# A complex state scan: output products batched over four column quarters, six state buffers, scan results in PSUM

### Which function is being tuned?

```python
bu_re = jnp.einsum('gpc,blgc->blgp', bb_re, uf)
bu_im = jnp.einsum('gpc,blgc->blgp', bb_im, uf)
...
acc_re, acc_im, hz_re, hz_im = lax.associative_scan(combine, (ar, ai, bu_re, bu_im), axis=1)
...
y = (jnp.einsum('gcp,blgp->blgc', c_re.astype(f32), h_re)
     - jnp.einsum('gcp,blgp->blgc', c_im.astype(f32), h_im)
     + d_skip.astype(f32) * uf)
y = jax.nn.gelu(y).reshape(bsz, l, SSM_WIDTH)
...
return y.astype(u.dtype), h_re[:, -1], h_im[:, -1]
```

### Which lines change?

- Outputs are no longer made after each step. After steps 4k+4 and 4k+5 TensorE makes the products of the four steps 4k to 4k+3: for each of the four terms in turn, one matmul into each of the four quarters of 32 channels. Half of the 32 matmul records comes after the first of the two steps, half after the second.
- For that there are six buffers `h` (two before), and only one `ps_y`.
- The two scans write to two PSUM banks `ps_g` (an SBUF tile `g` before), and the four `h` products read them there.
- The last column of `h` is copied by ScalarE to `ends` in each step; the two subtractions and additions that make `hlast` run once, at the end, on VectorE.
- The guest has one PSUM bank and one row buffer (two before), so its second group waits for the copy of its first. `mixT` is allocated after the scan.

```diff
 class RowProduct:
-        self.pair = min(2, self.count)
+        self.pair = min(pair, self.count)
...
-            if k == 0 and g >= 2:
-                pe.wait_ge(self.row_ready, g - 1)
+            if k == 0 and g >= self.pair:
+                pe.wait_ge(self.row_ready, g - self.pair + 1)
...
 def ssm_scan(nc, kept, hlast, ident, guest):
+    NH = 6
...
-        g = st.sb("g", [P, 2, SEQ])
-        h = [st.sb(f"h{b}", [P, 4, SEQ]) for b in range(2)]
+        h = [st.sb(f"h{b}", [P, 4, SEQ]) for b in range(NH)]
+        ends = st.sb("ends", [P, 4, ST])
...
-        ps_y = [st.ps(f"ps_y{b}", [P, 512]) for b in range(2)]
+        ps_g = [st.ps(f"ps_g{e}", [P, 512]) for e in range(2)]
+        ps_y = st.ps("ps_y", [P, 512])
...
-            def outputs(j):
-                pe.wait_ge(h_ready, j + 1)
-                k, q = divmod(j, 4)
-                if q == 0 and k >= 2:
-                    pe.wait_ge(y_ready, k - 1)
-                for e, c in enumerate((0, 1, 2, 2)):
-                    last = nc.tensor.matmul(ps_y[k % 2][32 * q:32 * q + 32, :], cT[:, c, j, :, :].rearrange("p g c -> p (g c)"),
-                                            h[j % 2][:, e, :], start=(e == 0), stop=(e == 3))
-                last.then_inc(h_used, 1)
+            def outputs(k, first):
+
+                if first == 0:
+                    pe.wait_ge(h_ready, 4 * k + 4)
+                    if k >= 1:
+                        pe.wait_ge(y_ready, k)
+                for e, c in ((0, 0), (1, 1)) if first == 0 else ((2, 2), (3, 2)):
+                    for q in range(4):
+                        j = 4 * k + q
+                        last = nc.tensor.matmul(ps_y[32 * q:32 * q + 32, :], cT[:, c, j, :, :].rearrange("p g c -> p (g c)"),
+                                                h[j % NH][:, e, :], start=(e == 0), stop=(e == 3))
+                if first == 2:
+                    last.then_inc(h_used, 1)
...
                 sums(j)
-                if j >= 1:
-                    outputs(j - 1)
-            outputs(ST - 1)
+                if j >= 4 and j % 4 < 2:
+                    outputs(j // 4 - 1, j % 4 * 2)
+            for first in (0, 2):
+                outputs(ST // 4 - 1, first)
...
-                    (own if e else own.go)(V.tensor_tensor_scan(out=g[:, e], data0=mag[:, j:j + 1].to_broadcast([P, SEQ]), data1=ps_f[e][:, :], initial=0.0,
+                    (own if e else own.go)(V.tensor_tensor_scan(out=ps_g[e][:, :], data0=mag[:, j:j + 1].to_broadcast([P, SEQ]), data1=ps_f[e][:, :], initial=0.0,
...
-                if j >= 2:
-                    dve.wait_ge(h_used, j - 1)
+                if j >= NH:
+                    dve.wait_ge(h_used, (j - NH) // 4 + 1)
+                    dve.wait_ge(end_kept, j - NH + 1)
...
-                    (own if n == 3 else own.go)(V.tensor_tensor(h[j % 2][:, n], g[:, x], z, ALU.mult))
-                for e, op in ((0, ALU.subtract), (1, ALU.add)):
-                    (own if e else own.go)(V.tensor_tensor(hlast[:, e, j:j + 1], h[j % 2][:, 2 * e, SEQ - 1:SEQ], h[j % 2][:, 2 * e + 1, SEQ - 1:SEQ], op))
+                    (own if n == 3 else own.go)(V.tensor_tensor(h[j % NH][:, n], ps_g[x][:, :], z, ALU.mult))
                 dve.sem_inc(h_ready, 1)
-                if j % 4 == 0 and j >= 4:
+                if j % 4 == 2 and j >= 6:
                     skip(j // 4 - 1)
             skip(ST // 4 - 1)
+            dve.wait_ge(end_kept, ST)
+            for e, op in ((0, ALU.subtract), (1, ALU.add)):
+                own(V.tensor_tensor(hlast[:, e, :], ends[:, 2 * e, :], ends[:, 2 * e + 1, :], op))
...
         def _(act):
+            def keep_end(j):
+
+                act.wait_ge(h_ready, j + 1)
+                nc.scalar.copy(ends[:, :, j], h[j % NH][:, :, SEQ - 1]).then_inc(end_kept, 1)
+
+            for j in range(4):
+                keep_end(j)
             left = list(range(ada.count))
             for k in range(SW // P):
+                for j in range(4 * k, 4 * k + 4) if k else range(0):
+                    keep_end(j)
                 while left and (left[0] + 1) * KD <= (4 * k + 5) * STEPS:
                     ada.store(act, left.pop(0))
...
-            return Conditioning(nc, ctx, a, "ada2", 4, 6, 2, cT, m_rows, ones)
+            return Conditioning(nc, ctx, a, "ada2", 4, 6, 2, cT, m_rows, ones, pair=1)
```

More of the change, by code:

```diff
@@ L217, with __init__ @@
     ROWS = P // QUADS
-    def __init__(self, nc, ctx, name, w, bias, CH, g0, g1, nbuf, KP, xT, rows, n, ones):
+    def __init__(self, nc, ctx, name, w, bias, CH, g0, g1, nbuf, KP, xT, rows, n, ones, pair=2):
         self.nc, self.xT, self.rows, self.n, self.ones = nc, xT, rows, n, ones
@@ L250, in load @@
             if e == 0 and self.bias is not None:
-                if g >= 2:
-                    eng.wait_ge(self.summed, g - 1)
+                if g >= self.pair:
+                    eng.wait_ge(self.summed, g - self.pair + 1)
                 q0 = (self.g0 + g) * self.QUADS
-                eng.dma_start(self.bias[g % 2][0:P - self.ROWS + 1:self.ROWS, :], self.bias_view[q0:q0 + self.QUADS, :]).then_inc(self.bias_loaded[g % 2], 16)
+                eng.dma_start(self.bias[g % self.pair][0:P - self.ROWS + 1:self.ROWS, :], self.bias_view[q0:q0 + self.QUADS, :]).then_inc(self.bias_loaded[g % self.pair], 16)
     def multiply(self, pe, first, steps):
@@ L263, in multiply @@
                 pe.wait_ge(self.w_loaded[b], 16 * (piece // self.nbuf + 1))
-            if k == 0 and g >= 2:
-                pe.wait_ge(self.row_ready, g - 1)
+            if k == 0 and g >= self.pair:
+                pe.wait_ge(self.row_ready, g - self.pair + 1)
             for q in range(self.QUADS):
                 r0 = q * self.ROWS
-                ins = self.nc.tensor.matmul(self.ps[g % 2][r0:r0 + self.ROWS, 0:self.CH], self.xT[:, k, :],
+                ins = self.nc.tensor.matmul(self.ps[g % self.pair][r0:r0 + self.ROWS, 0:self.CH], self.xT[:, k, :],
                                             self.w[b][:, i, q * self.CH:(q + 1) * self.CH], start=(k == 0), stop=(k == KD - 1 and self.bias is None))
@@ L272, in multiply @@
             if k == KD - 1 and self.bias is not None:
-                pe.wait_ge(self.bias_loaded[g % 2], 16 * (g // 2 + 1))
+                pe.wait_ge(self.bias_loaded[g % self.pair], 16 * (g // self.pair + 1))
                 for q in range(self.QUADS):
                     r0 = q * self.ROWS
-                    ins = self.nc.tensor.matmul(self.ps[g % 2][r0:r0 + self.ROWS, 0:self.CH], self.ones[r0:r0 + 1, 0:self.ROWS],
-                                                self.bias[g % 2][r0:r0 + 1, :], start=False, stop=True)
+                    ins = self.nc.tensor.matmul(self.ps[g % self.pair][r0:r0 + self.ROWS, 0:self.CH], self.ones[r0:r0 + 1, 0:self.ROWS],
+                                                self.bias[g % self.pair][r0:r0 + 1, :], start=False, stop=True)
             if k == KD - 1:
@@ L284, in store @@
     def store(self, act, g):
-        if g >= 2:
-            act.wait_ge(self.row_stored[g % 2], 16 * self.QUADS * (g // 2))
+        if g >= self.pair:
+            act.wait_ge(self.row_stored[g % self.pair], 16 * self.QUADS * (g // self.pair))
         act.wait_ge(self.summed, g + 1)
-        self.nc.scalar.copy(self.row[g % 2][:, :], self.ps[g % 2][:, 0:self.CH]).then_inc(self.row_ready, 1)
+        self.nc.scalar.copy(self.row[g % self.pair][:, :], self.ps[g % self.pair][:, 0:self.CH]).then_inc(self.row_ready, 1)
         act.wait_ge(self.row_ready, g + 1)
@@ L293, in store, with __init__ @@
             r0 = q * self.ROWS
-            act.dma_start(self.rows[:, c0:c0 + self.CH], self.row[g % 2][r0:r0 + self.n, :]).then_inc(self.row_stored[g % 2], 16)
+            act.dma_start(self.rows[:, c0:c0 + self.CH], self.row[g % self.pair][r0:r0 + self.n, :]).then_inc(self.row_stored[g % self.pair], 16)
     def stored(self, act):
         for b in range(self.pair):
-            act.wait_ge(self.row_stored[b], 16 * self.QUADS * ((self.count - b + 1) // 2))
+            act.wait_ge(self.row_stored[b], 16 * self.QUADS * ((self.count - b + self.pair - 1) // self.pair))
 class Conditioning(RowProduct):
-    def __init__(self, nc, ctx, a, name, g0, g1, nbuf, cT, m_rows, ones, KP=2):
-        super().__init__(nc, ctx, name, a["w_ada"], a["b_ada"], 512, g0, g1, nbuf, KP, cT, m_rows, NC9, ones)
+    def __init__(self, nc, ctx, a, name, g0, g1, nbuf, cT, m_rows, ones, KP=2, pair=2):
+        super().__init__(nc, ctx, name, a["w_ada"], a["b_ada"], 512, g0, g1, nbuf, KP, cT, m_rows, NC9, ones, pair)
     @classmethod
@@ L1714, in ssm_scan @@
         s_ready = st.sem("s_ready")
+        end_kept = st.sem("end_kept")
         ada = guest(ctx)
@@ L1784, in skip @@
             def skip(k):
-                dve.wait_ge(h_used, 4 * k + 4)
+                dve.wait_ge(h_used, k + 1)
                 if k >= 1:
                     dve.wait_ge(s_ready, k)
```

(4 more changed lines are left out.)

### What did one profiled run look like?

How to read it: one execution, slowest core, us unless ns; L and a number is a source line. 1 busy time by engine, 2 the same in 40 slices (tenths; PEclk the granted TensorE clock), 3 DMA queues, 4 the chain that set the end, 5 groups by cost and what they waited for, 6 DMA issues and landing times. The chain is left out here.

```text
span 4300.9 us, 46129 instructions
## 1 busy us (share of the span) xinstructions
PE 3665.9 (85%) x17517; PEld 2809.0 (65%) x17517; DVE 2921.7 (68%) x4347; ACT 820.4 (19%) x1223; POOL 1958.0 (46%) x1097
## 2 busy tenths in 40 slices
PE   4468996546999779669989999999889999999993
PEld 1146885423223567469878888888768887888881
DVE  5417963473777221359957766777379999999994
ACT  0012221321000221022111111111122232222320
POOL 1113467200766023124222222233179999999992
PEclk8668998577999789879999999999989999999997
DMA  8874333104322223332279999999699999999987
GB/s 329 297 260 131 109 105 130 41 10 165 127 106 79 70 81 118 117 109 79 95 291 420 416 422 422 422 422 422 265 359 355 362 347 354 352 353 360 346 298 256
DMA packets 245729, 1054.39 MB, mean 245 GB/s; under 512 B 31441, under 2 KB 96465, under 8 KB 159233
## 3 DMA queue, kind: packets, MB, share of 16 engines
q1 hardware_dynamic: 164202, 521.35, 33.4%
q0 software_dynamic: 69216, 470.65, 27.6%
q10 hardware_dynamic: 12112, 59.74, 3.6%
HBM read 989.01 MB, written 66.83 MB: 245 GB/s over the span
## 5 line engine op out<-in xcount | busy, mean ns | idle before, releaser
L2653 PE MATMUL dgate_ps_h<-dense_hT,dgate_u 128*128 128x256 f32 x3712 | 819.9, 380 | 1.5 <-DMA dgate_u<-in_peer_u_tiles 1.4
L2653 PEld LDWEIGHTS dgate_ps_h<-dense_hT,dgate_u 128*128 128x128 f32 x3712 | 699.0, 191 | 94.0 <-DMA dgate_u<-in_peer_u_tiles 2.7
L2857 PE MATMUL peer_ps_y<-peer_vhigh,peer_whigh 128*128 128x512 f32 x1536 | 602.1, 392 | 49.6 <-POOL peer_vlow L2838 49.6
L2838 POOL TENSOR_TENSOR peer_vlow<-peer_v,peer_vhigh 128x1024 fp32r<-128x1024 f32 x192 | 601.4, 3139 | 27.9 <-ACT peer_vhigh L2886 20.7
L2857 PE MATMUL peer_ps_y<-peer_vlow,peer_whigh 128*128 128x512 f32 x1536 | 599.7, 390 | 0.0
L2857 PE MATMUL peer_ps_y<-peer_vhigh,peer_wlow 128*128 128x512 f32 x1536 | 599.6, 390 | 0.0
L2626 DVE CUSTOM_DVE_ANT_0 dgate_ring<-dgate_ring,dgate_h 128x2048 f32<-128x2048 f32 x192 | 437.6, 2288 | 162.2 <-DMA dgate_ring<-in_peer_u,experts 162.1
L2587 POOL DMA_INDIRECT dgate_ring<-in_peer_u,experts x192 | 227.9, 1187 | 596.2 <-DVE peer_dots L2626 582.6
L2917 DVE SCALAR_TENSOR_TENSOR peer_acc<-peer_ring,peer_weight,peer_acc 128x2048 f32<-128x2048 f32 x127 | 404.8, 3187 | 1.5
L2886 ACT CAST peer_vhigh<-peer_v 128x1024 fp32r<-128x1024 f32 x256 | 269.6, 1054 | 672.1 <-PE peer_ps_y L2857 649.4
L2857 PEld LDWEIGHTS peer_ps_y<-peer_vhigh,peer_whigh 128*128 128x128 f32 x1536 | 289.6, 189 | 117.1 <-POOL peer_vlow L2838 57.0
(11 more groups left out here) (465 smaller groups left out, 5108.6 us busy)
## 6 DMA issues: line engine op xcount, KB each, us to landing
peer_v<-in_peer_v SPq DMA_DIRECT2D x256, 512.0 KB, 6.1
dgate_u<-in_peer_u_tiles SPq DMA_DIRECT2D x116, 1024.0 KB, 9.9
ada_w<-in_w_ada SPq DMA_DIRECT2D x32, 2048.0 KB, 18.0
ada_w<-in_w_ada SPq DMA_DIRECT2D x32, 1024.0 KB, 7.4
ins_w<-in_w_in POOLq DMA_DIRECT2D x32, 916.0 KB, 7.0
inp_raw<-in_w_in SPq DMA_DIRECT2D x64, 458.0 KB, 3.3
scratch_gate_tab<-peer_acc ACTq DMA_DIRECT2D x6, 4096.0 KB, 19.1
peer_g<-scratch_gate_tab SPq DMA_DIRECT2D x32, 768.0 KB, 7.8
```

What stands on the lines that cost most here:

```text
L2653: ins = nc.tensor.matmul(ps_h[tile % 2][:, 0:DT], u[tile % NU][:, k, :], dense_hT[:, k, :], start=(k == 0), stop=(k == KD - 1))
L2838: nc.gpsimd.tensor_tensor(low[n % NL][:, :], v[n % NR][:, :], high[n % NH][:, :].bitcast(F32), ALU.subtract).then_inc(low_by_pool, 1)
L2857: last = nc.tensor.matmul(ps_y[number % BANKS][:, :], w[w_part][:, j, t * P:(t + 1) * P], (high[n % NH], low[n % NL])[v_part][:, q * 512:( ...
```

### How long did it take before?

| | before |
|---|---|
| time, median of 3 runs | 4298.21 us (4291.2 to 4313.04) |
| profiled execution, its own time | 4302.76 us |
| its span in the trace | 4300.9 us |
| mean granted TensorE clock | 0.913 |
| TensorE (PE) busy, whole span | 3665.9 us (85%) |
| VectorE (DVE) busy, whole span | 2921.7 us (68%) |
| scan stage: first scan starts, last scan starts | 1094.52 us, 1403.59 us |
| PE busy from 1120 to 1320 us | 200.00 of 200 us, at clock 1.00 |
| DVE busy from 1120 to 1320 us | 155.99 of 200 us |

### What did the forecast say?

TensorE bounds the scan stage at 10.09 us a step, VectorE afterwards; 31 x (10.0 - 7.95) = 63 us saved, about 3 back for the guest, so 60 us less: 4238 us, range 4222 to 4260.

### Did it help?

Run time went down by 1.0%.

| | before | after |
|---|---|---|
| time, median | 4297.52 us (4 runs) | 4256.95 us (4 runs, 4244.96 to 4258.37) |
| ratio to before, 95% interval | | 0.9895 (0.9876 to 0.9915) |
| profiled execution, its span | 4300.9 us | 4256.6 us |
| first scan starts | 1094.52 us | 1094.36 us |
| last scan starts | 1403.59 us | 1356.33 us |

The kernel is 40.6 us faster by the medians. Up to its first scan the trace stands where it stood; the stage is 45.4 us shorter, and the span 44.3.

What follows compares the result with a forecast made beforehand.

Steps and rivals of the forecast that it cites:

- The main cause: Output products on TensorE: sixteen records over four quarters hold it about 1.8 us, 0.9 per step instead of 3.56.
- reading and writing PSUM: VectorE's scans and products: PSUM costs about the same, since products and scans read PSUM already.
- the forecast's price for them: The four h products on VectorE: about 2.5 us a step, four of 683 and 724 ns, pipelined.
- The two small operations for the last state: VectorE's step: dropping the small hlast operations helps by a few tenths.
- the guest's wait: The guest's second group waits once for ScalarE's copy behind h(15): about 3 us back.
- VectorE's own step: Scans 2.33 us, products 2.48, h about 2.5, skip term 0.19 and hand-overs: about 7.8 us a step.
- The bursts of outputs don't fit the gaps fully: TensorE's outputs in the scan loop: for this the step is taken as 7.95 us, above VectorE's about 7.8.
- The tail: After the last scan: unchanged, since the last outputs come as one batch of about 3.6 us.

### Why was the prediction right about the direction and too large in size?

The prediction said: TensorE bounds the scan stage; spreading the output products over four quarters frees it; VectorE then sets steps of 7.95 us; 63 us less in the loop, 3 back for a wait of the guest (the conditioning product that TensorE makes between the steps), 60 us in all, 4238 us, in a range of 4222 to 4260. The kernel fell from 4297.52 to 4256.95 us, 40.6 us, and the stage by 45.4; the time lies in the range by 3 us.

**The main cause** was as forecast. The outputs' products went one after another into one quarter of 32 channels and held TensorE 3.56 us of a step of 10.09; in four quarters they run beside each other, and sixteen records hold it 1.85 us, 0.93 per step. With that order alone put back, and everything else of the change kept, the kernel took 4300.14 us, ratio to before 1.0008 (0.9996 to 1.002): none of the gain is left.

**What PSUM does was not seen.** The prediction said that reading and writing PSUM would cost VectorE about the same, and for the single operation that holds: a scan takes 1216 ns for 1208. It took this for the end of the matter. But with the scans writing to SBUF as before, the kernel took 4282.46 us, and its stage 24.5 us longer than the changed kernel's: the four products of the states, `h`, then have both inputs in SBUF, run while GpSimd builds the next tables, and take 900 ns instead of 683. With GpSimd's tables left out they were back at 686 ns and the stage at 274.27 us (changed kernel 274.07), though the scans still wrote to SBUF. So the quarters freed TensorE, and PSUM kept VectorE and GpSimd apart, now that steps of 8 us make them overlap; the scans in PSUM without the quarters gained nothing, the quarters without PSUM 15 us, both 41. That the forecast's price for them, about 2.5 us for the four, came out was luck: it holds at this length of step because the scans went to PSUM, and the prediction had no such reason. The Trainium skill states this rule (SBUF — State Buffer, "Who interferes with whom"): a VectorE instruction with two SBUF inputs contends with a GpSimd instruction that reads SBUF, and one with at most one SBUF input, outside the 2-port modes, doesn't. The trace agrees: products with one input in PSUM took 683 ns beside the same GpSimd work. The kernel before showed it, too: the mean of 724 ns, against a median of 685, was a few early steps in which four such products took 3.72 us beside GpSimd. The prediction quoted the mean and didn't ask.

**One part stands untested.** The two small operations for the last state (`hlast`) went out of the steps in every run, and no run puts them back alone. Before, they held VectorE 0.23 us of each step. Where VectorE sets the step this may carry a part of the gain; an estimate from that row is at most 0.23 x 31, about 7 us.

**The size was off in the loop.** From first to last scan the forecast was 31 x 7.95 = 246.4 us plus 3 for the guest's wait, and the trace has 262.0: 12.5 more. Three terms of the sum make it up.

- VectorE's own step was put at 7.8 us with the skip term in it: 7.5 of operations and 0.3 between them. The operations came as forecast (2.34 for the scans, 2.48 each for `h` and the products, 0.16 a step for the skip term), but a step without the skip term took 7.85 to 7.93, so 0.55 to 0.63 us lies between them, 0.22 of it from the scans to `h` and 0.25 from `h` to the products. With the outputs spread evenly over the steps and the guest's copy early, the loop took 248.19 us, where 31 x 7.8 is 241.8. This term is the largest: 6.4 us (about 1 of it three steps of 8.26 to 8.28 in which the clock fell).
- The guest's wait was put at 3 us and cost 6.85. The guest has one PSUM bank, and its next group waited for a copy that stood in ScalarE's order behind the end of step 15; TensorE stood still 4.09 us for it and then ran at a granted clock of 0.50 (0.62 on average in the 8 us from 1220 us). With that copy moved ahead, the step fell from 13.49 to 7.93 us and the loop from 261.97 to 255.12: 3.85 us above the forecast.
- "The bursts of outputs don't fit the gaps fully" was given 0.15 us a step, 4.65 us in all. What this missed is the clock. TensorE, no longer the limit, pauses about 2 us in steps with the skip term; in one such place (pause 2.03 us) the granted clock was then 0.50 for 6 us, the step took 9.90 us, and TensorE's lead was gone, so that steps with outputs took 8.39 us, its own length, and not 7.93. Against 255.12 us, the spread outputs gave 248.19: 6.9 us, 2.3 above the forecast (1.7 of the 6.9 are the last step, where the clock happened to hold).

**The tail was not unchanged.** From the start of the last scan to the end of the last gelu it took 10.43 us before and 12.10 after, 1.7 more. The last batch of 32 records was put at 3.6 us and took 5.46, after a pause of 5.19, at a granted clock of 0.70 (1361 to 1368 us):

```profile
1361.48 5.46 PE L1752 MATMUL scan_ps_y<-scan_h,ssm_cT 128*32 128x512 f32 x32 [5.19 <-DVEq L1830]
```

12.5 + 1.7 make up the 14.6 us between a forecast of 60 and a stage 45.4 us shorter; the rest is the rounding of 309.1 - 249.4 to 60. The further 5 us to the median's 40.6 lie within the interval of the ratio (0.9876 to 0.9915, 37 to 53 us).

### What carries over to other kernels?

Small matmuls with 32 output columns should follow one another in different quarters, not in the same one: a change of loop order was worth 3.8 times on them. When the limiting engine is relieved, look at what the shorter step makes run side by side: here VectorE and GpSimd, kept apart by putting one input in PSUM. An engine that stops being the limit gets pauses, and a batch placed evenly across the steps keeps TensorE's pauses short (0.25 to 1.05 us here in place of about 2, though the clock still fell after two of them); a single buffer shared with another engine's queue needs its release early in that queue.

### What was not expected of the hardware?

- Four VectorE products with both inputs in SBUF took 3.72 us beside GpSimd's work and 2.50 without; GpSimd's operation under them took 1.59 us, otherwise 1.27. With one input in PSUM both stayed at their shorter times.
- TensorE's granted clock fell to 0.50 after a pause of 2.03 us between stretches at 1.00, and stayed there for 6 us though TensorE was busy throughout. Another pause of 2.03 us, at 1324.56, had no such end: from 1316 to 1332 us of the changed kernel TensorE was busy 13.98 of 16 us and the clock stayed at 1.00. Of the five pauses of 1.89 to 2.03 us in its loop, three were followed by a fall. And the clock fell once, to 0.62 on average from 1212 to 1216 us, though the trace shows TensorE without a pause since 1182.69. So no length of pause decides it in these rows. Four windows of the changed kernel:

```profile
core 0: us, PE busy (x) PEld busy (x) DVE busy (x) ACT busy (x) POOL busy (x), PEclk, DMA share, GB/s
...
1204.00:1212.00 8.00, 8.00 (x33) 2.80 (x30) 6.92 (x10) 0.00 (x0) 6.65 (x6) 0.98 0.00 0
1212.00:1220.00 8.00, 6.80 (x12) 2.26 (x10) 6.75 (x10) 0.92 (x4) 6.63 (x6) 0.81 0.69 263
...
1316.00:1324.00 8.00, 6.54 (x21) 2.19 (x20) 7.52 (x11) 0.91 (x4) 6.24 (x7) 1.00 0.51 185
1324.00:1332.00 8.00, 7.44 (x31) 2.56 (x35) 7.38 (x11) 0.20 (x1) 6.10 (x7) 1.00 0.19 79
```

The Trainium skill (TensorE: Matmul & The Clock Gate, "What's actually happening") describes such a gate with two levels, full speed when busy and half when idle. The two levels agree with these rows; the fall at 1212 us came with TensorE busy, and there "half when idle" does not fit the trace.
